# Hybrid gated layer on eight cores: an earlier start for one load of x, and a new order of the opening blocks

### Which function is being tuned?

```python
h = rmsnorm(x, pre_g)
z = h @ w_in                                   # 1024 x 6160
a_u, a_v, a_gate, b_q, b_k, b_v, b_gate, b_lr = split(z)
# branch A: spatial gating in chunks of 128 tokens
a_out = chunked_sgu(gelu(a_u), gelu(a_v), a_ln_g, a_ln_b, a_w_s, a_b_s) * silu(a_gate)
# branch B: gated linear attention, 4 heads, chunks of 64 tokens
log_a = log_sigmoid(b_lr @ w_a2 + b_a2) / 16
o = gla_chunked(b_q, b_k, b_v, log_a)          # decays are exp of cumulative sums of log_a
b_out = rmsnorm_per_head(o, b_norm_g) * silu(b_gate)
y = concat(a_out, b_out) @ w_out
out = x + rmsnorm(y, post_g)
```

### What was edited?

Three moves; no work is added or left out.

- SyncE issues the load of x of tile 4 when `ag0` has landed, and no longer when `ag1` has; the waits for Q and for the cast of `w_s`, which lies in the same buffer, stay.
- TensorE computes the low rank of tile 2 behind the first v0 block and not ahead of it, and the gates of tiles 2 and 3 and the low rank of tile 3 one v0 block later. The list of bank uses follows.
- ScalarE computes the decays for q of tile 0 ahead of the copy of the low rank of tile 3 and of log decay 2, and the decays for k of tile 0 ahead of log decay 3.

```diff
@@ -54,8 +54,8 @@
 def list_of_uses(ntiles):
 
     uses = []
-    uses += [("Bs", 0), ("hT", 0), ("Bs", 1), ("lr", 0), ("hT", 1), ("gl", 0), ("lr", 1), ("hT", 2), ("gl", 1), ("hT", 3), ("lr", 2)]
-    uses += [("v0", 0), ("gl", 2), ("lr", 3), ("v0", 1), ("gl", 3), ("v0", 2), ("v0", 3)]
+    uses += [("Bs", 0), ("hT", 0), ("Bs", 1), ("lr", 0), ("hT", 1), ("gl", 0), ("lr", 1), ("hT", 2), ("gl", 1), ("hT", 3)]
+    uses += [("v0", 0), ("lr", 2), ("v0", 1), ("gl", 2), ("lr", 3), ("v0", 2), ("gl", 3), ("v0", 3)]
     uses += [("q", 0), ("q", 1), ("q", 2), ("q", 3), ("k", 0), ("k", 1), ("kdT", 0), ("sc", 0), ("k", 2), ("v1", 0), ("kdT", 1), ("sc", 1),
              ("k", 3), ("v1", 1), ("kdT", 2), ("sc", 2), ("v1", 2), ("kdT", 3), ("sc", 3), ("v1", 3)]
     for t in range(G):
@@ -318,7 +318,7 @@
         sy.dma_start(out=flat(wTf), in_=w_s[:, :]).then_inc(ld_wT, 16)
         sy.wait_ge(s_Q, 2)
         sy.wait_ge(s_wTb, 1)
-        sy.wait_ge(ld_w["ag1"], 16)
+        sy.wait_ge(ld_w["ag0"], 16)
         load_xn(G)
         sy.wait_ge(ld_wo[1], 16)
         sy.dma_start(out=pgB[:, :], in_=post_g.partition_broadcast(128)).then_inc(ld_pgB, 16)
@@ -543,13 +543,13 @@
         transposed_h(2)
         gate(1)
         transposed_h(3)
+        by_token("v0", 0)
         low_rank(2)
-        by_token("v0", 0)
+        by_token("v0", 1)
         gate(2)
         low_rank(3)
-        by_token("v0", 1)
+        by_token("v0", 2)
         gate(3)
-        by_token("v0", 2)
         by_token("v0", 3)
         for t in range(G):
             by_feature("q", t)
@@ -786,13 +786,13 @@
         log_decay(1)
         copy_lr(2)
         copy_v(0, 0)
+        decays_q(0)
         copy_lr(3)
         log_decay(2)
         copy_v(0, 1)
-        decays_q(0)
+        decays_k(0)
         copy_v(0, 2)
         log_decay(3)
-        decays_k(0)
         copy_v(0, 3)
         decays_q(1)
         decays_k(1)
```

### What did one profiled run look like?

The page is one execution under the profiler, slowest core; times in us unless marked ns, Lnnn a source line. Parts: engine busy times, 40 slices in busy tenths (PEclk is TensorE's granted clock), DMA queues, the critical chain, the costliest instruction groups (busy, mean ns, idle before and its releaser), DMA issues.

```text
span 530.9 us, 13535 instructions; the slowest of 8 cores (528.6 to 530.9 us)
## 1 busy us (share of the span) xinstructions
PE 508.8 (96%) x5092; PEld 342.2 (64%) x5092; DVE 282.0 (53%) x582; ACT 295.9 (56%) x581; POOL 254.5 (48%) x262
## 2 busy tenths in 40 slices
PE   3799999799999999999999999999999999999995
PEld 1486567687456667585767658476775857676672
DVE  3647486154234547374564647464463746646362
ACT  3664664456432755556475656637565564656461
POOL 5690152357633545536354553625455363536441
PEclk9999999989999999999999999999999999999999
DMA  7999999973252322322332231242223113312011
GB/s 193 173 170 168 183 168 171 188 128 116 94 167 89 100 62 90 50 82 61 70 101 62 91 79 54 61 86 84 60 90 81 61 54 69 101 21 95 17 41 41
DMA packets 42082, 51.40 MB, mean 97 GB/s; under 512 B 31201, under 2 KB 31329, under 8 KB 42018
## 3 DMA queue, kind: packets, MB, share of 16 engines
q1 hardware_dynamic: 36546, 31.74, 21.9%
q0 software_dynamic: 4896, 18.38, 20.4%
q10 hardware_dynamic: 576, 0.40, 0.2%
HBM read 51.73 MB, written 8.39 MB: 113 GB/s over the span
## 4 chain that ended last, share of the span: by engine, by line
PE 83%; DVE 5%; DMA 5%; issue 2%; ACT 2%; POOL 2%; another core or an unknown queue 1%; DVEq 0%; ACTq 0%; POOLq 0%; SPq 0%
PE pb L393 28%; PE pb L382 27%; PE po L498 18%; DMA xn<-x 2%; DMA wreg<-x 2%; PE pb L441 1%; PE pb L473 1%; PE po L462 1%; PE po L457 1%; DMA boT<-bo 1%; PE pb L428 1%; POOL edk L1176 1%; PE pb L406 1%; PE pb L515 1%
## 5 line engine op out<-in xcount | busy, mean ns | idle before, releaser
L393 PE MATMUL pb<-hT,wi_ag 128*128 128x128 bf16 x1024 | 61.5, 222 | 3.0 <-ACT vg L709 3.0
L393 PEld LDWEIGHTS pb<-hT,wi_ag 128*128 128x128 bf16 x1024 | 59.9, 99 | 3.3 <-issue 3.1
L393 PE MATMUL pb<-hT,wi_au 128*128 128x128 bf16 x1024 | 59.9, 219 | 0.0
L382 PE MATMUL pb<-wi_v,hT 128*128 128x512 bf16 x256 | 59.8, 386 | 0.0
L393 PEld LDWEIGHTS pb<-hT,wi_au 128*128 128x128 bf16 x1024 | 58.2, 98 | 1.8 <-issue 0.6
L382 PE MATMUL pb<-wi_bg,hT 128*128 128x512 bf16 x256 | 58.2, 379 | 0.0
L382 PE MATMUL pb<-wi_av,hT 128*128 128x512 bf16 x256 | 58.0, 379 | 0.0
L1213 POOL TENSOR_TENSOR xr<-xr,t 128x1024 f32<-128x1024 f32 x15 | 35.2, 2350 | 38.0 <-DVE t L1009 38.0
L1176 POOL TENSOR_TENSOR edk<-cs 128x256 f32<-128x256 f32 (+1 forms) x44 | 40.3, 948 | 25.9 <-DVE cs L898 25.9
L1199 POOL TENSOR_TENSOR usg<-usg,t 128x1024 f32<-128x1024 f32 x13 | 30.7, 2359 | 34.0 <-DVE t L973 34.0
L498 PE MATMUL po<-wreg,boT 128*128 128x512 bf16 x192 | 45.4, 379 | 0.9 <-DVE boT L954 0.9
(11 more groups left out here) (198 smaller groups left out, 958.5 us busy)
## 6 DMA issues: line engine op xcount, KB each, us to landing
xr<-x SPq DMA_DIRECT2D x16, 512.0 KB, 4.3
out<-xr SPq DMA_DIRECT2D x15, 512.0 KB, 2.7
xn<-x SPq DMA_DIRECT2D x12, 512.0 KB, 5.0
wreg<-w_out POOLq DMA_DIRECT2D x2, 2048.0 KB, 31.7
wi_v<-w_in POOLq DMA_DIRECT2D x2, 1024.0 KB, 19.1
wi_bg<-w_in POOLq DMA_DIRECT2D x2, 1024.0 KB, 29.1
wi_av<-w_in POOLq DMA_DIRECT2D x2, 1024.0 KB, 39.6
wi_au<-w_in POOLq DMA_DIRECT2D x2, 1024.0 KB, 48.0
```

Source lines behind the costliest of these rows:

```text
L382: ins = te.matmul(pt[:, :], lhsT=hT[:, c, :], rhs=wi[what][:, c, :], start=(c == 0), stop=(c == 7))
L393: ins = te.matmul(pt[:, j * 128:(j + 1) * 128], lhsT=wi[what][:, c, j * 128:(j + 1) * 128], rhs=hT[:, c, :], start=(c == 0), stop=(c == 7))
```

### How long did it take before?

| what | value |
|---|---|
| time, median of 3 runs | 531.49 us (531.21 to 531.56) |
| profiled execution, its own time | 531.98 us |
| its span on the slowest core | 530.9 us |
| spans of the eight cores | 528.6 to 530.9 us |
| TensorE (PE) busy | 508.8 us, 96% |
| ScalarE (ACT), VectorE (DVE), GpSimd (POOL) busy | 56%, 53%, 48% |
| granted TensorE clock in 40 slices of 13.3 us | 9 tenths or more in all but the ninth slice (106 to 119 us), which has 8 |
| DMA busy share in the first ten slices | 7 9 9 9 9 9 9 9 7 3 tenths |

### What was predicted before the run?

The prediction took TensorE to bind once the pipeline is full, busy 96% of the span. Its terms summed as 531.5 - 5.1 - 0.3 + 0.7 = 526.8 us, with a range of 525.8 to 529.2.

### Faster or slower?

Faster: a run takes 0.91% less time than it did.

The changed kernel takes 526.65 us (median of 5 runs, 526.11 to 527.42) against 531.56 for the kernel before (5 runs, 531.21 to 532.07): a ratio of 0.9909, with a 95% interval of 0.9895 to 0.9922, 4.9 us less. The profiled execution took 526.65 us, with a span of 525.6 us on its slowest core (523.0 to 525.6 over the eight). The ratios with an interval are estimated over the runs; the quotient of two medians can differ from them by up to 0.0007.

The account below looks back on a forecast made before the run.

Parts of the forecast that it names:

- TensorE's pause of 2.95 us at 103 us comes from ScalarE sitting on x.: At 102.8 us TensorE waits 2.95 us for ScalarE's GELU to free a bank; ScalarE sat behind tile 4's square of x.
- The slower clock after the pause costs 1.6 us more, and the wait for h 0.56.: After the pause, 64 ag matmuls take 5.33 us against 3.74, 1.6 more; tile 4's transposes then wait 0.56 for h.
- x starts near 86.4 us, keeps its 10.5 us and lands near 97.: Tile 4's load: ag0 lands at 85.2 us, the wait for Q decides, about 86.4; with 10.5 us x lands near 97.
- ag1 loses a quarter of the bandwidth, lands 2 us later, and TensorE waits 0.7 us.: x takes a quarter of ag1's transfer: last 5.6 us become 7.5, landing near 94, not 92.0; 0.7 us of waiting charged.
- The case that was feared most: ag1 at half bandwidth lands near 97.7, TensorE waits over 4 us, clock falls: about 531.9 us; chance of slower 0.04.
- The new order in front saves 0.3 us.: In front, a v block goes where TensorE waited 0.33 us for hT of tile 2; 0.3 us counted as saved.
- TensorE-bound tiles carry the gain to the end.: After the early part, TensorE-bound tiles should carry the summed gain through to the end, giving 526.8 us.
- the main term: Around the load of x of tile 4: pause, slower ag matmuls and wait for h, together about 5.1 us saved.

### Why the prediction came out right, and which of its steps did not hold

The main cause of the 4.9 us is the earlier load of x of tile 4: on the slowest core it started at 87.7 us and no longer at 92.0, so that ScalarE, which squares this x, no longer holds up the GELUs for which TensorE stood still for 2.95 us. With that load alone the kernel took 528.99 us against 533.46 for the kernel before beside it, a ratio of 0.9909 (0.9895 to 0.9924); the whole change had 0.9909 in the runs of the result and 0.9896 (0.9882 to 0.9909) beside the load alone. With the new front alone the kernel took 533.9, a ratio of 1.0002.

Tile 4 is the fifth tile of 128 tokens, h its scaled x, and hT is h transposed. The v0 blocks and the ag blocks are products of a tile with the weights for the values of branch B and for the gate of branch A; ag0 and ag1 are the two halves of the latter weights.

- *TensorE's pause of 2.95 us at 103 us comes from ScalarE sitting on x.* Right, and shown from two sides. With x earlier the pause is gone on all eight cores. With x as late as ever but its square moved behind the GELUs of tile 2, the pause went too, and the kernel took 529.08 us, 4.4 less. In the kernel before ScalarE stood idle for 6.53 us while the products that the GELUs of tile 2 needed came ready behind the waiting square. The Trainium skill says of this, in "PSUM — Partial Sum Buffer", section "Engine vs sequencer instructions": "ScalarE/VectorE/GpSimdE queues are strict FIFO." The trace agrees.
- *The slower clock after the pause costs 1.6 us more, and the wait for h 0.56.* The total of 2.2 us was right, and its cause was not. On two cores of the kernel before the clock did not fall: the 64 ag matmuls took 3.73 us instead of 5.33, and the transposes then waited 2.14 and 2.15 us for h instead of 0.56. From the restart to the transposes it is 5.86 to 5.89 us on seven of the eight cores, at either clock. Only on the eighth, where the block took 6.26 us, did the clock decide, by 0.2 us; with the new front alone it decided on four of eight cores, by 0.1 to 0.4 us. What took the time was the chain from the square over the GELUs, the statistics of v, the gate sums and the scaling of x to h; it moved forward with x. The step that failed is the 1.6 us charged to the clock.
- *x starts near 86.4 us, keeps its 10.5 us and lands near 97.* On the slowest core it started at 87.7 and its square began at 97.70, early enough for every GELU of tile 2. The start came 1.3 us later than forecast because Q, the constant part of branch A's gating, was later on that core, with its front; it is made from the weights that lie in x's buffer, and of SyncE's waits ahead of this load the one for Q ended last.
- *ag1 loses a quarter of the bandwidth, lands 2 us later, and TensorE waits 0.7 us.* A landing near 94 and a second half of the block due at 93.5 give 0.5; the other 0.2 went unsaid, and the trace of the one core that waited has it between landing and first matmul (92.9 and 93.15). The charge was too large for the runs of the result: there ag1 landed at a median of 91.35 us over the cores, against 91.4 before, and seven of the eight cores waited for nothing; one waited 1.88 us. In the runs of the experiments the charge was about right, with ag1 later on all cores: the load alone shows waits of 0.8 to 2.4 us on seven cores, and x moved ag1's median landing from 93.45 or 93.85 (late x) to 94.05 or 94.45 (early x), so by 0.2 us with the old front and 1.0 with the new. Part of those waits is not x's doing, since with the late x and the later square ag1 also came 0.5 to 1.3 us late for four cores. The Trainium skill says in "DMA: Bandwidth & Descriptors", section "Queues, rings and completion order", that each DMA engine takes turns, packet by packet, between the queues it has work for. No run here shows the turns themselves. What the runs show beside that: x took 9.8 to 11.6 us next to the weights, where the chain shows its length, and the median load into the same buffer, over the whole kernel, takes 4.0 to 5.7, core by core. The case that was feared most, ag1 at half the bandwidth and a wait of over 4 us, did not come: the longest wait for ag1 was 1.88 us, and 2.42 with the load alone.
- *The new order in front saves 0.3 us.* It did not. The v0 block that was to fill the 0.33 us wait for hT came early for its own weights and waited for them 0.47 to 1.00 us on four of the eight cores. Over all the traces, 15 of 24 cores with the new order waited for these weights, and 1 of 24 with the old. On the slowest core its first two blocks then took 3.57 and 2.92 us, against 3.28 and 1.90 before; such a block takes 1.90 once TensorE is at its pace, so the slow matmuls of the start lasted further into the second block, behind that wait; the granted clock of this stretch reads 1.00 in both kernels and does not explain it, so what made them slow stays open. The q blocks began 1.16 us later on that core; over all cores their median start moved only from 29.31 to 29.17 us. Without the earlier load the new front changed nothing, because the wait for x that followed swallowed any lead or lag: the first output block began 25.1 to 25.6 us after the square of x, wherever the q blocks had begun.
- *TensorE-bound tiles carry the gain to the end.* Right: the first output block came 5.05 us earlier by the median of the cores (122.14 against 127.19), and the time fell by 4.9.

So 526.8 us was met by 526.65 with two terms wrong in opposite directions, 0.3 us credited to the front and 0.7 charged for ag1. Without either the sum gives 526.4, which also lies within the runs (526.11 to 527.42): the main term is borne out, and that the forecast came within 0.15 us is luck.

### What carries over to other kernels?

A load that one engine needs for the next tile can stop another engine through the list order: look at what stands behind the waiting instruction, and either start the load earlier or move the waiting instruction down the list, which here brought nearly the same (0.9912 against 0.9909). After a pause, read how long it is from the restart to the next wait on several cores, some with the lower clock and some without, before charging the clock: the slower block may only fill a wait. Work moved into a gap needs all its inputs there, weights too, and a lead gained ahead of a later wait is worth nothing until that wait is gone.

### What did the runs show of the hardware?

The clock does not fall after every pause of this length: with pauses of 2.6 to 4.0 us ahead of the same 64 matmuls, two of eight cores of the kernel before ran them at 3.73 us and a granted clock of 1.00, that is 2.4 GHz (3.05 and 3.17 us of pause), and the others took 5.05 to 6.26. A third core with 3.05 us of pause was among the slower ones, and so was the core with the shortest pause, 2.60 us, whose granted clock read 0.50, that is 1.2 GHz, from 105 to 108 us. The same kernel took 531.56 us in the runs of the result and 533.46 in those of the experiments, 0.4% apart. In the changed kernel ag1 landed at a median of 91.35 us in the one and 94.45 in the other, and TensorE waited for it on one core in the one and on seven in the other; why is not shown.
